# Three chunks of keys in place of four for the local heads: a half key tile whose rounded rows share one stationary with their remainders

## The chip, the cores and the metric

One Trainium2 chip, all 8 NeuronCores, one launch. Each core computes 64 of the 512 rows and writes them; no core waits for another. The metric is the device time in microseconds of the slowest core; less is better. Names of engines: TensorE (PE, matrix products; PEld is its load of the stationary operand), VectorE (DVE), ScalarE (ACT), GpSimd (POOL), and SyncE (SP), whose queue issues nearly all transfers from HBM.

## The reference, cut to what matters

One layer of a transformer trunk on x (512 x 2048, float32): RMSNorm, an input projection whose columns serve three groups of heads, an output projection with residual, then a gated MLP (2 x 5632 wide) with a causal convolution. The change is in group B, eight query heads over two shared key and value heads. A query of chunk c (chunks of 64) sees the keys of the chunks c-1 and c alone:

```
def band(t):
    tc = t.reshape(B, nc, CHUNK, B_KV_HEADS, HEAD_DIM)
    tp = jnp.pad(tc, ((0, 0), (W_CHUNKS - 1, 0), (0, 0), (0, 0), (0, 0)))
    return jnp.concatenate([tp[:, j:j + nc] for j in range(W_CHUNKS)], axis=2)
...
s = jnp.where(valid[None, :, None, None, None, :], s, -jnp.inf)
sink = jnp.broadcast_to(sinks.astype(jnp.float32).reshape(1, 1, B_KV_HEADS, G, 1, 1), s.shape[:-1] + (1,))
p = jax.nn.softmax(jnp.concatenate([s, sink], axis=-1), axis=-1)[..., :-1]
```

A core has 66 query rows: its own 64 and, for the convolution, the 2 ahead of them. These belong to the chunk before, so all its rows together see three chunks, 192 keys.

## The kernel before, in words

The 512 key rows are placed so that the core's own rows are the last ones; they are four tiles ("quarters") t = 0 to 3 of 128 rows. Every x row is held as two fp32r tensors, `acts_hi` (rounded) and `acts_lo` (the remainder). Weights of the first blocks are split likewise: ScalarE rounds a tile of the ring into `w_hi` (step "split", helper line 918), VectorE subtracts and leaves the remainder in `w_lo` (line 1172, both inputs in SBUF). `three` (lines 1444 to 1446) then makes one product from three fp32r ones: hi by hi, hi by lo, lo by hi.

The input projection is a list of 80 half-megabyte tiles (`IN_ORDER`): key block and indexer (tiles 0 to 15), `aq` (16 to 23), `ak` (24 to 31), `bkv` (32 to 39, keys and values of group B), three query blocks `cq`, `bq0`, `bq1` (40 to 63, in plain float32, with two 64-row products side by side in a bank, lines 1466 and 1475), and `xv`/`av` (64 to 79). Then come 32 tiles of the output projection, 176 of the up and gate projection, 88 of the down projection. A tile of `bkv` has two k blocks of 128; for the key quarters t = 2 and 3 each takes three products, twelve to a tile, accumulated in the banks 2 and 3. The local heads thus have 256 keys (`B_KEYS`), the oldest 64 of which are masked for every row.

The order on each engine is one list of steps, written out by `program_steps`. A step stands at a number: the weight tile after whose quarter it comes, by default from the code of `program_steps`, or from the table `PLACES`. Every engine walks the list and issues its part of each step. Small results go through the banks 4, 5 and 6 in turn (`shared_uses`), and a step's PE part waits until the former user of its bank has been read. Steps that matter here: "evac" of `bkv` (ScalarE copies from the banks into `nat`, the keys, and `v_b`, the values, scaled by the row's `rstd1`), "knorm", "kroot", "kscale", "kturn" (norms of keys, their root on GpSimd at line 821, scaling on VectorE at line 1230, transposition on PE at line 1670), "scores" (PE line 1707, VectorE line 1288), "soft", "turn", "mix", "bias_load" and "bias_mask" (tables of biases, GpSimd lines 864 to 890), "xhalf" and "mixedx" (pieces of the `xv` stage; VectorE line 1322).

A weight tile is loaded once its place is free: SP waits in `load_tile` and `load_two` (line 748 for a pair of tiles, 1 MB) for `pair_done`, a count of tiles that PE has finished. Many places open as the keys are done with: at tile 28 and 32, at `KEYS_END` = 40 and at 41.

```
pe.wait_ge(*acc_emptied[b])                      # fresh(b), line 1439
acc_emptied[t] = (in_evac, tiles_evacuated(b, tiles.index(t)))
```

The first product of a block in a bank waits so for the ScalarE copies of the block before. For the first edge rows of `cq` (bank 3, tile 41) this is the last copy of the "evac" of `bkv`.

## Time and profile before

| | |
|---|---|
| median of 3 runs | 662.04 us (660.91 to 662.45) |
| the profiled execution | 662.01 us, of which 660.2 us span on the slowest core (core 3) |
| spans of the 8 cores | 652.0 to 660.2 us |
| busy: PE, DVE, ACT, POOL on core 3 | 621.7, 190.5, 167.3, 55.5 us |
| granted TensorE clock, mean | 0.989 to 1.000 by core |
| moved by DMA | 202.69 MB, mean 307 GB/s |

Time is that of one execution on the slowest core; the span runs from its first to its last instruction. PE is shown busy nearly throughout, and the DMA engines too: which of the two sets the end has to be read stage by stage, from the windows and the chain of waits.

### The profile page before, as it was taken

The numbers are of one execution on the slowest core, as the hardware profiler recorded it, in microseconds if no ns is written. First come the engines' busy times: TensorE is split into PE (matmuls) and PEld (weight loads), VectorE is DVE, ScalarE is ACT, GpSimd is POOL, SyncE is SP. The second block draws the span as 40 slices with busy tenths as digits, with TensorE's granted clock in tenths as the row PEclk, the third lists the DMA queues.
The fourth block names the chain that finished last, engine by engine and source line by source line (L and its number), as shares of the span: only waits on it lengthen the run. The fifth ranks groups of instructions, "written<-read, shape, count | busy, mean of one in ns | idle before, by whom it ended". The sixth has DMA issues, their size and how long they took to land.

```text
span 660.2 us, 7125 instructions; the slowest of 8 cores (652.0 to 660.2 us)
## 1 busy us (share of the span) xinstructions
PE 621.7 (94%) x2794; PEld 284.9 (43%) x2794; DVE 190.5 (29%) x414; ACT 167.3 (25%) x339; POOL 55.5 (8%) x85
## 2 busy tenths in 40 slices
PE   4999999999999999999999999999999999977675
PEld 3877678782238982223333333333333333211111
DVE  3764879844668310040110111011001101000000
ACT  5876742524356530010210111011101100000000
POOL 2000001163533020000000000000000000000000
PEclk9998999999999999999999999999999999989799
DMA  7999946589999999999999999999999999999993
GB/s 214 292 303 325 331 137 244 164 274 285 314 313 308 360 295 329 338 322 341 325 330 329 329 327 335 338 338 338 319 339 335 331 336 341 336 332 333 339 335 129
DMA packets 40907, 202.69 MB, mean 307 GB/s; under 512 B 4848, under 2 KB 11776, under 8 KB 22122
## 3 DMA queue, kind: packets, MB, share of 16 engines
q1 hardware_dynamic: 40170, 200.66, 91.5%
q0 software_dynamic: 704, 1.58, 1.1%
q8 instruction: 22, 0.36, 0.3%
q14 instruction: 11, 0.09, 0.1%
HBM read 201.65 MB, written 0.57 MB: 306 GB/s over the span
## 4 chain that ended last, share of the span: by engine, by line
PE 79%; DMA 14%; DVE 3%; ACT 2%; issue 1%; SPq 0%; DVEq 0%; ACTq 0%
PE bank L1594 23%; PE bank L1459 15%; DMA w_two<-in_w_down 13%; PE bank L1466 8%; PE bank L1444 7%; PE bank L1446 6%; PE bank L1445 6%; PE bank L1475 4%; PE bank L1500 2%; PE bank L1755 2%; PE bank L1617 2%; PE bank L1707 2%; DMA w_raw<-in_w_ckv 1%; DVE w_lo L1172 1%; ACT w_hi L918 1%
## 5 line engine op out<-in xcount | busy, mean ns | idle before, releaser
L1594 PE MATMUL bank<-w_two,x2T 128*66 128x512 f32 x320 | 140.0, 594 | 0.0
L1459 PE MATMUL bank<-w_two,gated 128*64 128x512 f32 x296 | 72.6, 624 | 19.5 <-DMA w_two<-in_w_down 19.5
L1594 PEld LDWEIGHTS bank<-w_two,x2T 128*66 128x66 f32 x320 | 43.3, 138 | 94.7 <-issue 94.6
L1404 DVE SCALAR_TENSOR_TENSOR conv<-bank,conv_par,conv 128x64 f32<-128x64 f32 x88 | 18.9, 277 | 217.2 <-ACT conv L1119 216.8
L1444 PE MATMUL bank<-w_hi,acts_hi 128*128 128x512 f32 (+2 forms) x192 | 73.6, 383 | 1.3 <-DVE w_lo L1172 1.2
L1446 PE MATMUL bank<-w_hi,acts_lo 128*128 128x512 f32 (+2 forms) x192 | 72.1, 375 | 0.0
L1445 PE MATMUL bank<-w_lo,acts_hi 128*128 128x512 f32 (+2 forms) x192 | 72.0, 375 | 0.0
L1459 PE MATMUL bank<-w_two,x2T 128*64 128x512 f32 x288 | 68.1, 602 | 0.0
L1459 PEld LDWEIGHTS bank<-w_two,gated 128*64 128x64 f32 x296 | 19.9, 141 | 70.7 <-DMA w_two<-in_w_down 36.8
L1172 DVE TENSOR_TENSOR w_lo<-w_raw,w_hi 128x1024 fp32r<-128x1024 f32 (+1 forms) x40 | 45.4, 1145 | 12.4 <-ACT w_hi L918 12.3
L918 ACT ACTIVATE w_hi<-w_raw 128x1024 fp32r<-128x1024 f32 (+1 forms) x40 | 38.5, 991 | 29.4 <-PE bank L1446 28.0
L918 ACT ACTIVATE g_nat<-bank,columns 66x512 f32<-66x512 f32 x11 | 7.5, 682 | 144.8 <-PE bank L1594 144.8
L1444 PEld LDWEIGHTS bank<-w_hi,acts_hi 128*128 128x128 f32 (+1 forms) x192 | 35.9, 187 | 13.2 <-DVE w_lo L1172 4.2
L1446 PEld LDWEIGHTS bank<-w_hi,acts_lo 128*128 128x128 f32 (+1 forms) x192 | 35.9, 187 | 7.3
L1445 PEld LDWEIGHTS bank<-w_lo,acts_hi 128*128 128x128 f32 (+1 forms) x192 | 36.0, 188 | 6.2
L1459 PEld LDWEIGHTS bank<-w_two,x2T 128*64 128x64 f32 x288 | 18.3, 136 | 33.9 <-issue 32.2
L918 ACT ACTIVATE d_nat<-bank 128x512 f32<-128x512 f32 (+1 forms) x4 | 2.4, 596 | 106.2 <-PE bank L1459 106.2
L1431 DVE TENSOR_TENSOR resid<-bank,resid 64x512 f32<-64x512 f32 x3 | 2.1, 684 | 79.8 <-PE bank L1759 79.8
L1466 PE MATMUL bank<-w_two,oT 128*64 128x512 f32 x88 | 22.0, 608 | 0.0
L1466 PE MATMUL bank<-w_two,xq_own 128*64 128x512 f32 x88 | 21.8, 607 | 0.0
L1444 PE MATMUL bank<-probs_hi,x_hi 128*128 128x264 f32 x64 | 19.3, 302 | 0.0
L1119 ACT ACTIVATE conv<-bank,conv_par 128x64 f32<-128x64 f32 x44 | 14.2, 402 | 17.4 <-PE bank L1617 17.4
(228 smaller groups left out, 633.5 us busy)
## 6 DMA issues: line engine op xcount, KB each, us to landing
w_two<-in_w_up SPq DMA_DIRECT2D x76, 1024.0 KB, 26.2
w_two<-in_w_down SPq DMA_DIRECT2D x37, 1024.0 KB, 31.2
w_raw<-in_w_in SPq DMA_DIRECT2D x32, 512.0 KB, 17.6
w_two<-in_w_out SPq DMA_DIRECT2D x15, 1024.0 KB, 22.1
w_raw<-in_w_up SPq DMA_DIRECT2D x24, 512.0 KB, 25.6
w_two<-in_w_q SPq DMA_DIRECT2D x11, 1024.0 KB, 7.7
w_two<-in_x_and_v SPq DMA_DIRECT2D x7, 1024.0 KB, 12.7
w_raw<-in_w_down SPq DMA_DIRECT2D x13, 512.0 KB, 31.0
```

Source lines behind the costliest of these rows:

```text
L918: ins = nc.scalar.activation(dst, src, ACT.Copy, scale=scale)
L1119: ins = nc.scalar.activation(conv[:, j, :], heads4(g_bank)[:, j, 0:OWN], ACT.Identity, scale=cp[:, 2:3], bias=cp[:, 3:4])
L1172: v.tensor_tensor(w_lo[slot][:, :, 0:m], w_raw[slot][:, :, 0:m], wide(w_hi[:, i % HI_RING, :, 0:m]), ALU.subtract).then_inc(lo_ready, 1)
L1404: ins = v.scalar_tensor_tensor(conv[:, j, :], window, cp[:, tap:tap + 1], conv[:, j, :], ALU.mult, ALU.add)
L1444: nc.tensor.matmul(o, l_hi, r_hi, start=start, stop=False)
L1445: nc.tensor.matmul(o, l_hi, r_lo, start=False, stop=False)
L1446: return nc.tensor.matmul(o, l_lo, r_hi, start=False, stop=stop)
L1459: ins = nc.tensor.matmul(bank[b][OWN * k:OWN * (k + 1), :], lhs(k), tile_of(i)[:, k, :], start=first, stop=last)
L1466: ins = nc.tensor.matmul(bank[b][OWN * k:OWN * (k + 1), :], own_of(k), tile_of(i)[:, k, :], start=first, stop=last)
L1475: ins = nc.tensor.matmul(bank[b][at:at + stationary.shape[-1], :], stationary, tile_of(i - 1 + n)[:, k, :], start=first, stop=last)
L1500: ins = nc.tensor.matmul(bank[AV_BANK][:, cols], values[:, k, HD * h:HD * (h + 1)], mixed_x[:, (2 * j + k) % MIXED_X_RING, cols], start=j ...
L1594: ins = nc.tensor.matmul(bank[b][0:ROWS, :], x2T[:, 2 * j + part, :], tile_of(i)[:, part, :], start=j == 0 and part == 0, stop=j == PAIRS ...
```

## The change

`B_KEYS` goes from 256 to 192. Quarter 3 (the newest 128 rows) is multiplied as before. Of quarter 2 only the nearer 64 rows are wanted. A new step "near" on GpSimd (place 18) copies their rounded rows and their remainders, for each k block side by side, into `near_rows`: four copies, each 128 partitions by 8 k blocks by 64 rows. A stationary of 128 columns then holds both, and one pass of `w_hi` gives hi by hi in the rows 0 to 63 of bank 2 and lo by hi in the rows 64 to 127; a second product of the 64 rounded rows alone by `w_lo` adds into rows 0 to 63. The halves are added on evacuation: ScalarE copies the upper half to SBUF, VectorE adds, ScalarE scales. The semaphores `xq_ready`, `q_folded` and `q_copied` are now shared with this and have new names. Key tiles, values, transpositions, masks, scores and softmax take 64 + 128 keys. Two GpSimd memsets of masked keys are dropped, a 64-row copy of `rstd1` is added on VectorE, and about 40 places are new.

```
-B_KEYS = 256
+B_KEYS = 3 * CHUNK
+B_TILES = ((2, CHUNK), (3, P))
...
-    ("scores", 0): 41.75, ("scores", 1): 43.75, ("scores", 2): 48, ...
+    ("scores", 0): 43.5, ("scores", 1): 43.75, ("scores", 2): 48, ...
-    ("soft", 0): 43.75, ("soft", 1): 47, ("soft", 2): 48.75, ...
+    ("soft", 0): 44.25, ("soft", 1): 47.5, ("soft", 2): 49.25, ...
-    ("xhalf", 0): 62.5, ("xhalf", 1): 63, ("xhalf", 2): 64.5, ...
+    ("xhalf", 0): 62.25, ("xhalf", 1): 62.75, ("xhalf", 2): 63.75, ("xhalf", 3): 64.5, ...
...
+    put(18, ("near",))
...
+            elif kind == "near":
+                t, rows = B_TILES[0]
+                pool.wait_ge(x_ready, KT)
+                pool.wait_ge(sq_summed, KT // COL_GROUPS)
+                for n, acts in enumerate((acts_hi, acts_lo)):
+                    for half in range(2):
+                        ins = nc.gpsimd.tensor_copy(near_rows[:, HALF_K * half:HALF_K * (half + 1), n, :], acts[:, half, t, :, P - rows:])
+                ins.then_inc(rows_copied, 1)
...
+                if name == "bkv":
+                    (low, rows), (high, _) = B_TILES
+                    act.wait_ge(in_full, full_before[b] + 1)
+                    act.wait_ge(squares_used, norm_no[("knorm", BLOCK["ak"], TT - 1)] + 1)
+                    near = squares[0:rows, :]
+                    copy(near, bank[low][rows:, :], half_copied)
+                    act.wait_ge(pair_done, last)
+                    copy(nat[:, high, 0:256], bank[high][:, 0:256], None, rstd1[:, high:high + 1])
+                    act.wait_ge(half_folded, 1)
+                    copy(nat[0:rows, low, 0:256], near[:, 0:256], None, rstd1_low[0:rows])
+                    copy(v_b[0:rows, 0, :], near[:, 256:], in_evac, rstd1_low[0:rows])
+                    copy(v_b[:, 1, :], bank[high][:, 256:], in_evac, rstd1[:, high:high + 1])
+                    continue
...
+            elif kind == "evac" and step[1] == BLOCK["bkv"]:
+                low, rows = B_TILES[0]
+                dve.wait_ge(half_copied, 1)
+                v.tensor_tensor(squares[0:rows, :], bank[low][0:rows, :], squares[0:rows, :], ALU.add).then_inc(half_folded, 1)
...
+        def local_keys(i, part, first, last):
+
+            j, hi, lo = IN_ORDER[i][1], w_hi[:, i % HI_RING], w_lo[slot_of[i]]
+            (low, n), (high, _) = B_TILES
+            if part == 0:
+                if first:
+                    pe.wait_ge(rows_copied, 1)
+                    fresh(low)
+                    acc_emptied[low] = (in_evac, tiles_evacuated(BLOCK["bkv"], 0))
+                near = [near_rows[:, 2 * j + k] for k in range(2)]
+                nc.tensor.matmul(bank[low][:], near[0].rearrange("p a r -> p (a r)"), hi[:, 0, :], start=first, stop=False)
+                for k in range(2):
+                    nc.tensor.matmul(bank[low][0:n, :], near[k][:, 0, :], lo[:, k, :], start=False, stop=False)
+                ins = nc.tensor.matmul(bank[low][:], near[1].rearrange("p a r -> p (a r)"), hi[:, 1, :], start=False, stop=last)
+                if last:
+                    ins.then_inc(in_full, 1)
+            elif part != 2:
+                k = part // 2
+                if first and k == 0:
+                    fresh(high)
+                    acc_emptied[high] = (in_evac, tiles_evacuated(BLOCK["bkv"], 1))
+                ins = three(bank[high][:], quarter(acts_hi, high, 2 * j + k), quarter(acts_lo, high, 2 * j + k), hi[:, k, :], lo[:, k, :],
+                            first and k == 0, last and k == 1)
+                if k:
+                    ins.then_inc(pair_done, 1)
```

## Rows read from the trace of the kernel before

**Rows 1.** The page: busy time, and the chain by engine.

```profile
PE 621.7 (94%) x2794; PEld 284.9 (43%) x2794; DVE 190.5 (29%) x414; ACT 167.3 (25%) x339; POOL 55.5 (8%) x85
...
PE 79%; DMA 14%; DVE 3%; ACT 2%; issue 1%; SPq 0%; DVEq 0%; ACTq 0%
```

**Rows 2.** The chain in order of time, the tail: start us, us, what.

```profile
547.32 11.94 PE bank L1459 x55
559.25 32.14 DMA w_two<-in_w_down
...
623.08 29.16 DMA w_two<-in_w_down
```

**Rows 3.** Windows of the whole span: busy by engine, PEclk, DMA share, GB/s.

```profile
80.00:100.00 20.00, 20.00 (x88) 15.48 (x87) 14.01 (x23) 7.73 (x11) 0.00 (x0) 1.00 0.50 167
...
240.00:260.00 20.00, 20.00 (x128) 7.71 (x126) 1.08 (x4) 1.39 (x4) 1.43 (x3) 1.00 1.00 321
...
620.00:640.00 20.00, 15.09 (x54) 4.14 (x56) 0.69 (x1) 0.60 (x1) 0.00 (x0) 0.91 0.99 335
```

**Rows 4.** Windows around the end of the keys and the stages behind.

```profile
138.00:153.00 15.00, 15.00 (x77) 9.62 (x78) 5.29 (x8) 4.82 (x10) 9.50 (x12) 1.00 0.75 248
153.00:222.00 69.00, 68.13 (x428) 33.82 (x424) 46.77 (x123) 35.23 (x100) 22.16 (x28) 1.00 1.00 317
222.00:240.00 18.00, 18.00 (x151) 17.87 (x151) 5.33 (x8) 7.96 (x18) 3.27 (x6) 1.00 0.91 317
```

**Rows 5.** Waits of SP's queue, 120 to 150 us: total, times, longest.

```profile
SPq L748 <- PE bank L1446: 27.0, 6, 5.2
```

**Rows 6.** PE's timeline, block bkv and first tiles of cq.

```profile
124.68 0.40 PE L1446 MATMUL bank<-w_hi,acts_lo 128*128 128x512 f32 x1
125.16 0.51 PE L1444 MATMUL bank<-w_hi,acts_hi 128*128 128x512 f32 x1
...
130.62 0.40 PE L1446 MATMUL bank<-w_hi,acts_lo 128*128 128x512 f32 x1
...
144.54 0.39 PE L1446 MATMUL bank<-w_hi,acts_lo 128*128 128x512 f32 x1
...
148.69 1.94 PE L1466 MATMUL bank<-w_raw,xq_own 128*64 128x512 f32 x8
150.56 1.04 PE L1475 MATMUL bank<-w_raw,xq_own 128*2 128x512 f32 x8
```

**Rows 7.** PE's timeline, scores of three local heads, then a wait.

```profile
200.66 1.46 PE L1707 MATMUL bank<-kT_b,qT 128*66 128x256 f32 x6
...
209.00 0.65 PE L1707 MATMUL bank<-kT_b,qT 128*66 128x256 f32 x2 [0.57 <-ACT qT L918]
```

**Rows 8.** Window of the stage in which GpSimd would copy.

```profile
68.00:76.00 8.00, 7.22 (x34) 4.07 (x34) 7.60 (x13) 7.79 (x12) 1.02 (x2) 1.00 1.01 342
```

**Rows 9.** PE's timeline in that stage: a wait for VectorE.

```profile
75.02 0.63 PE L1670 MATMUL bank<-ident,nat 128*128 128x128 f32 x4 [0.62 <-DVE nat L1230]
```

**Rows 10.** GpSimd's timeline: operations that read SBUF.

```profile
68.09 1.01 POOL L821 TENSOR_TENSOR columns<-columns,minus_half 128x4 f32<-128x4 f32 x1
...
124.32 2.16 POOL L869 TENSOR_TENSOR selection<-selection,kmask_ac 66x512 f32<-66x512 f32 x1 [21.60 <-issue]
131.48 0.23 POOL L819 TENSOR_SCALAR columns<-columns 128x32 f32<-128x32 f32 x1 [5.00 <-DVE columns L1224]
131.79 6.31 POOL L821 TENSOR_TENSOR columns<-columns,minus_half 128x32 f32<-128x32 f32 x1
...
139.98 1.38 POOL L880 TENSOR_SCALAR bias<-kmask_ac,columns 66x316 f32<-66x316 f32 x1
...
207.54 1.84 POOL L890 TENSOR_TENSOR bias_b<-bias_b,kmask_ac 66x768 f32<-66x768 f32 x1
```

**Rows 11.** VectorE's timeline beside the operation at 139.98.

```profile
139.34 1.72 DVE L1230 TENSOR_TENSOR nat<-nat,columns 128x512 f32<-128x512 f32 x2
```

**Rows 12.** VectorE's timeline: one form beside the operation at 207.54, and later.

```profile
207.93 1.60 DVE L1313 TENSOR_SCALAR soft_b<-soft_b,columns 66x256 f32<-66x256 f32 x1
...
211.44 0.35 DVE L1313 TENSOR_SCALAR soft_b<-soft_b,columns 66x256 f32<-66x256 f32 x1
```

**Rows 13.** Line 1172 of VectorE, 130 to 139 us: duration ns min/median/max.

```profile
L1172 DVE TENSOR_TENSOR w_lo<-w_raw,w_hi x3: 1226/1228/1276, 131.6 to 134.3; 128x1024 fp32r<-128x1024 f32 x3
```

**Rows 14.** ScalarE's timeline: last two copies of the evacuation of bkv.

```profile
148.97 0.48 ACT L918 ACTIVATE nat<-bank,columns 128x256 f32<-128x256 f32 x1
149.32 0.49 ACT L918 ACTIVATE v_b<-bank,columns 128x256 f32<-128x256 f32 x1
```

**Rows 15.** VectorE's timeline: first operation on scores.

```profile
152.75 0.69 DVE L1288 CUSTOM_DVE_ANT_0 soft<-bank,bias 66x512 f32<-66x512 f32 x1 [0.64 <-PE bank L1707]
```

More of the change, by code:

```diff
@@ L111 @@
 TURNED_BLOCKS = {"cq": 0, "bq0": 2, "bq1": 7}
+FOLDED = ["bkv", *TURNED_BLOCKS]
 EDGE_BANKS = {"cq": 3, "bq0": 1, "bq1": 3}
@@ L696, in norm_source @@
             return natq[0:ROWS, 0:g * w], (g, w), q_ss[0:ROWS, 0:g]
[L697 removed]
+        rows = slice(0, key_rows(b, step[2]))
+        return nat[rows, step[2], 0:g * w], (g, w), k_ss[rows, step[2] * g:(step[2] + 1) * g]
     def every_head(rows, heads, size):
@@ L958, in _ @@
                     copy(natq[0:OWN, :], bank[TURNED_BLOCKS[name]][OWN:, :])
-                    copy(natq[OWN:ROWS, :], bank[EDGE_BANKS[name]][0:HALO, :], q_copied)
+                    copy(natq[OWN:ROWS, :], bank[EDGE_BANKS[name]][0:HALO, :], half_copied)
                     continue
@@ L1055, in _ @@
                     act.wait_ge(shared_full, uses[("mix", 1)][0][2])
+                if group_of(HEAD_ORDER[m]) == "b":
+                    for k, (_, keys) in enumerate(B_TILES):
+                        copy(mixed[g - 2][0:keys, k, m % 4, :], heads4(shared)[0:keys, k, :], pT_ready if k else None)
+                    continue
                 for k in range(0, kts, 2):
-                    copy(mixed[k // 2 if g == 1 else g - 2][:, :, m % 4, :], heads4(shared)[:, k:k + 2, :], pT_ready if k == kts - 2 else None)
+                    copy(mixed[k // 2][:, :, m % 4, :], heads4(shared)[:, k:k + 2, :], pT_ready if k == kts - 2 else None)
             elif kind == "probs":
@@ L1228, in _ @@
                 dve.wait_ge(k_rstd_ready, k_norms.index(b) + 1)
-                view = nat[:, t, 0:g * w].rearrange("p (g w) -> p g w", g=g)
-                v.tensor_tensor(view, view, over(k_rstd[:, t * g:(t + 1) * g], g, w), ALU.mult).then_inc(k_normed, 1)
+                rows = slice(0, key_rows(b, t))
+                view = nat[rows, t, 0:g * w].rearrange("p (g w) -> p g w", g=g)
+                v.tensor_tensor(view, view, over(k_rstd[rows, t * g:(t + 1) * g], g, w), ALU.mult).then_inc(k_normed, 1)
             elif kind == "qscale":
@@ L1549, in mm @@
                 last, m = j == PAIRS - 1, width(i)
+                if name == "bkv":
+                    local_keys(i, part, j == 0, last)
+                    return
                 order = [(t, k) for t in tiles for k in range(2)] if last else [(t, k) for k in range(2) for t in tiles]
@@ L1668, in _ @@
                 pe.wait_ge(k_normed, normed_by[b])
-                for m, t in enumerate(tiles):
-                    ins = nc.tensor.transpose(bank[shared][:, m * P:(m + 1) * P], nat[:, t, j * P:(j + 1) * P], ident[:])
+                first = 0
+                for t in tiles:
+                    rows = key_rows(b, t)
+                    ins = nc.tensor.transpose(bank[shared][:, first:first + rows], nat[0:rows, t, j * P:(j + 1) * P], ident[0:rows, 0:rows])
+                    first += rows
                 ins.then_inc(shared_full, 1)
@@ L1708, in _ @@
             elif kind == "turn":
-                kts = 2 if group_of(HEAD_ORDER[step[1]]) == "b" else TT
                 pe.wait_ge(probs_ready, n)
-                transpose_rows(shared, soft_rows(soft_no[step[1]]), kts).then_inc(shared_full, 1)
+                if group_of(HEAD_ORDER[step[1]]) == "b":
+                    src, first = soft_rows(soft_no[step[1]]), 0
+                    for k, (_, keys) in enumerate(B_TILES):
+                        ins = nc.tensor.transpose(bank[shared][0:keys, k * ROWS:(k + 1) * ROWS], src[0:ROWS, first:first + keys], ident[0:ROWS, 0:ROWS])
+                        first += keys
+                else:
+                    ins = transpose_rows(shared, soft_rows(soft_no[step[1]]), TT)
+                ins.then_inc(shared_full, 1)
             elif kind == "mix":
@@ L1716, in _ @@
                 for k in range(kts):
-                    val = v_c[:, k, :] if g == 1 else v_b[:, k, (g - 2) * HD:(g - 1) * HD]
-                    ins = nc.tensor.matmul(bank[shared][:, 0:4 * ROWS], val, mixed_part(g, k).rearrange("p h r -> p (h r)"), start=k == 0, stop=k == kts - 1)
+                    keys = P if g == 1 else B_TILES[k][1]
+                    val = v_c[:, k, :] if g == 1 else v_b[0:keys, k, (g - 2) * HD:(g - 1) * HD]
+                    ins = nc.tensor.matmul(bank[shared][:, 0:4 * ROWS], val, mixed_part(g, k)[0:keys].rearrange("p h r -> p (h r)"), start=k == 0, stop=k == kts - 1)
                 ins.then_inc(shared_full, 1)
```

52 lines of the change are left out of this document (26 added, 26 removed).

## The prediction

> **What bounds the kernel now.** The page's first lines show PE busy for 621.7 of 660.2 us, and a chain that is 79% PE and 14% DMA [rows 1]. The chain in order of time shows where the 14% lie: from 559 us on it consists of waits for `w_down`, 32.14 us at first and 29.16 us last [rows 2]. So the end is set by transfers, though PE looks full. The windows say since when. The DMA engines are at a share of 0.50 at 80 to 100 us, at 1.00 at 240 to 260 and at 0.99 at 620 to 640 [rows 3]. Between lies the change: 0.75 at 138 to 153 us, 1.00 at 153 to 222, 0.91 at 222 to 240 [rows 4]. From 240 us the transfers run without a pause until the last weights, and the end can only come earlier if they stand earlier in their list at 240 us.
>
> What holds them back before is PE. At 120 to 150 us SP waits 27.0 us in six waits for products of line 1446, that is for tiles that PE must be done with before their places can be loaded [rows 5]. The idle share of the DMA engines is (1 - 0.75) x 15 = 3.8 us at 138 to 153 and (1 - 0.91) x 18 = 1.6 us at 222 to 240 [rows 4]: some 5.4 us that a faster PE could fill. A gain on PE in `bkv` therefore passes to the end up to about 5.4 us, and beyond that not.
>
> **The products of `bkv`.** Sixty products lie between the rows at 130.62 and 144.54 us, so one takes (144.54 - 130.62) / 60 = 0.232 us [rows 6]. A tile goes from 12 to 10, and there are 8 tiles: 16 x 0.232 = 3.71 us less. That a product of 128 columns with two unlike halves, or one of 64 columns, takes the same time I take from the scheme: both stream 512 columns. Gain **3.7**, bounds 3.5 to 3.8.
>
> **The wait at its start.** Before, PE makes three products into bank 2, the third at 124.68, and then waits for bank 3: the next starts at 125.16, 0.48 us later, so 0.25 us late [rows 6]. Now four products go into bank 2 first, and the wait for bank 3 shrinks by one product, at most by what it is. Gain **0.2**.
>
> **Scores and transpositions.** Six records of three heads' scores take 1.46 us [rows 7], 0.24 each and 0.49 a head with 256 keys. With 192 a head loses at most a quarter, 0.12; 8 heads give 0.97 at most. They lie in the `xv` stage, where PE also waits for ScalarE (0.57 us at 209.00 [rows 7]), so part of it turns into waits. Between 0 and 1.0 I take **0.6**. Two key transpositions of 64 rows for 128 give under 0.1 together, taken as **0.1**. Shorter softmax operations on VectorE and ScalarE, and the two dropped memsets, lie beside PE: nothing.
>
> **The four copies on GpSimd.** They stand behind the root that ends at 68.09 + 1.01 = 69.1 us [rows 10]. Nobody waits for them until `bkv` at 124 us, so GpSimd's own time is hidden. But at 68 to 76 us VectorE is busy for 7.60 of 8.00 us, ScalarE for 7.79, and PE for only 7.22 [rows 8]; PE waits there, 0.62 us for the scaling of `nat` [rows 9]. Whatever holds VectorE there holds PE. GpSimd can hold it: the form of line 1313 that takes 0.35 us took 1.60 when it started 0.39 us behind an operation of 1.84 us [rows 10, 12], a delay of 1.25. Yet it does not always: three remainders of line 1172 took 1.226 to 1.276 us, all the while a root of 6.31 us was running, which also reads SBUF [rows 10, 13], and two scalings beside an operation of 1.38 us took 1.72 together [rows 10, 11], the second perhaps 0.4 late. Bounds for the four: nothing (all as beside the root) and 4 x 1.84 x 512 / 768 = 4.9 us (each copy as long for its elements as the operation of 768, and VectorE held throughout). A copy has one input and not two, and VectorE's work there is mostly line 1172, whose rows show no delay; so I take 0.2 to 0.25 a copy, loss **0.9**.
>
> The Trainium skill, "SBUF — State Buffer", section "Who interferes with whom", speaks against the change here: a DVE instruction with two SBUF inputs contends with a GpSimd instruction that reads SBUF, and whichever is first holds the shared pair for its whole instruction. By that rule the loss is the upper bound; the rows at 131.79 do not agree with "whole", the one at 207.93 does.
>
> **The evacuation.** Before, the last copy starts at 149.32 and takes 0.49, done at 149.8; copies follow each other 0.35 us apart [rows 14]. `cq` begins at 148.69 and needs bank 3 at 150.56, 1.87 us later [rows 6]. Now four copies come behind the last product of `bkv`, and ScalarE waits among them for VectorE's addition, about 0.7 us (as the 512-wide row of [rows 15]), some of it behind that product. That is 4 x 0.35 = 1.4, the last copy's own 0.15 more, and 0.2 to 1.2 for the addition and the hand-overs: 1.8 to 2.8 against 1.87. Queued behind ScalarE's wait are only the last two `kT_a` copies, wanted by "scores" 0, 3.5 tiles on. Bounds 0 and 1.0, taken **0.3**, lost at the first edge rows of `cq`.
>
> **The places.** "scores" 0 moves from 41.75 to 43.5, directly ahead of "scores" 1. Four banks' worth of scores then meet three banks, and PE waits for one VectorE operation of 0.69 us [rows 15] in part: bounds 0 and 1.4, taken **0.3**. The table of biases that VectorE needs then is no later than before: its chain hangs on the root at 131.79, not on PE. In the `xv` stage the pieces come up to 0.75 of a tile earlier. The rows show 0.9 us of PE idle in 153 to 222 (69.00 - 68.13 [rows 4]); between 0.9 lost and 0.9 gained I take **0.2** gained.
>
> **The sum.** 3.7 + 0.2 + 0.6 + 0.1 - 0.9 - 0.3 - 0.3 + 0.2 = 3.3 us, within the 5.4 that the transfers can take up. The profiled execution took 662.01 us, of which the span 660.2; the median of the runs is 662.04, so the same. Forecast 662.0 - 3.3 = **658.7 us**. About 0.2% (1.3 us) is what a measurement of this kernel can tell from no change.
>
> **Rivals.**
> 1. GpSimd holds VectorE for whole instructions. For: [rows 12]. Against: [rows 13]. Loss 4.9 in place of 0.9: 662.0 - (4.2 - 4.9) = 662.7 us, no difference. Chance 0.11.
> 2. Slower. The same place, with copies as slow as the operation of 512 that took 2.16 us at 124.32 [rows 10]: 4 x 2.16 = 8.6 lost, 662.0 - 4.2 + 8.6 = 666.4 us. It decides from 4.2 + 1.3 = 5.5 us lost, 1.4 a copy. Against: that operation started while line 1172 ran and may itself have waited; and VectorE has 0.4 us of slack. Chance 0.04.
> 3. The transfers do not follow: PE is 3.3 us ahead but the gaps before 153 us are latencies of single transfers and no lack of places. Then only the 1.6 us at 222 to 240 remain: 660.4 us; if not even these, 662.0. For: the share is 1.00 at 153 to 222, so nothing can be caught up there. Against: SP's 27.0 us of waits [rows 5]. Chance 0.08.
> 4. The `xv` stage absorbs it: the new places fit worse, and PE ends that stage 2 us later than reckoned: 660.7 us. Chance 0.07.
> 5. Forecast: 0.70, by itself 656.6 (all scores gained, no loss to GpSimd, evacuation or banks: 3.7 + 0.2 + 1.0 + 0.1 + 0.2 = 5.2, and 0.2 of scatter) to 660.3.
>
> The range takes in rivals 3 and 4 in most part: 656.6 to 661.3 us. Chance of faster by over 0.2% (below 660.7): 0.70 and two thirds of rivals 3 and 4, and a little of 1: 0.83. Same: 0.13. Slower: 0.04.
>
> **What would show it.** In the profile after: 80 products of lines in `bkv` in about 18.6 us of PE time in place of 96; `cq` starts near 145.6 (before 148.69); four GpSimd copies near 69 us, and PE's start of `ak` at most 1 us later than before; the window that ends `bkv` with a higher DMA share; the chain's tail again waits for `w_down`, from about 556 us. Wrong would be: line 1172 with durations of 1.6 us or more at 69 to 75 us (rivals 1 and 2), or a DMA share at 138 to 153 us that stays at 0.75 while PE is ahead (rival 3).

## The result, and the profile after

| | before | after |
|---|---|---|
| median of 20 runs, on one chip | 662.48 us (660.91 to 665.73) | 660.49 us (658.96 to 691.5) |
| ratio after / before | | 0.9969, 95% interval 0.9958 to 0.9980 |
| profiled execution, its slowest core | 662.01 us, core 3 | 658.96 us, core 5 |
| first `iq_nat` transposition to the first product of the up projection, mean of 8 cores | 226.77 us | 225.46 us |

The change makes the kernel faster, by 0.31%, which is 2.0 us (1.3 to 2.8), where 3.3 was forecast. The 691.5 us is a run in which one die was slow; such runs are left out of every ratio here. The last line is PE's own gain between two fixed pieces of work, read as differences of start times in PE's timeline: 1.3 us. It moves from one execution to the next with what is told of stretch D below; the kernels below are compared by it and by shorter stretches of the same kind.

The page after, busy time and the chain by engine (compare [rows 1]):

```profile
PE 617.6 (94%) x2778; PEld 279.9 (43%) x2778; DVE 190.8 (29%) x416; ACT 168.1 (26%) x348; POOL 59.6 (9%) x87
...
PE 74%; DMA 15%; SPq 5%; DVE 3%; ACT 2%; issue 1%; DVEq 0%; ACTq 0%
```

The tail of the chain in order of time, start and us (compare [rows 2]):

```profile
545.28 15.62 PE bank L1496 x72
561.24 31.40 DMA w_two<-in_w_down
...
620.68 28.53 DMA w_two<-in_w_down
649.26 3.68 PE bank L1496 x16
```

The windows around the change (columns as in [rows 4]):

```profile
138.00:153.00 15.00, 14.96 (x78) 6.85 (x78) 7.14 (x15) 6.81 (x14) 10.54 (x13) 1.00 1.01 328
153.00:222.00 69.00, 67.39 (x427) 36.70 (x424) 45.34 (x118) 35.35 (x109) 20.41 (x23) 0.98 0.97 313
222.00:240.00 18.00, 18.00 (x150) 17.45 (x148) 4.16 (x6) 7.31 (x16) 3.49 (x7) 1.00 0.89 287
```

Sixteen products fewer, and the end is still set by `w_down`. (The 5% of SP's queue in the chain is the issuing of the first transfers, before 35 us, and has nothing to do with the change.) In the first window the DMA engines have gone from a share of 0.75 to 1.01: the transfers took the room that PE made. In the second they are now idle for (1 - 0.97) x 69 = 2.1 us, where before they were not, and PE is idle for 69.00 - 67.39 = 1.6 us where it was 0.9. So PE gains in `bkv` and loses part of it again in 153 to 222 us.

PE's timeline, the block `bkv` and the first tiles behind it:

```profile
123.64 0.39 PE L1537 MATMUL bank<-w_hi,near_rows 128*128 128x512 f32 x1
123.87 0.62 PE L1539 MATMUL bank<-w_lo,near_rows 128*64 128x512 f32 x2
124.32 0.40 PE L1540 MATMUL bank<-w_hi,near_rows 128*128 128x512 f32 x1
124.58 0.50 PE L1481 MATMUL bank<-w_hi,acts_hi 128*128 128x512 f32 x1
...
144.10 1.94 PE L1503 MATMUL bank<-w_raw,xq_own 128*64 128x512 f32 x8
146.02 1.04 PE L1512 MATMUL bank<-w_raw,xq_own 128*2 128x512 f32 x8
...
149.83 3.04 PE L1776 MATMUL bank<-kT_a,qT 64*66 64x512 f32 x8
152.80 1.94 PE L1503 MATMUL bank<-w_two,xq_own 128*64 128x512 f32 x8
```

The four products of a tile into bank 2 follow each other 0.23 us apart, the 64-column ones too, and bank 3 is 0.03 us late where it was 0.25 [rows 6]. The last two rows are the first loss. The scores of two heads take 152.80 - 149.83 = 2.97 us up to the next product, where before the same two heads, each by itself, took 1.01 and 1.00: 0.96 us more.

ScalarE's timeline, the evacuation:

```profile
143.36 0.60 ACT L935 ACTIVATE squares<-bank 64x512 f32<-64x512 f32 x1
143.98 0.47 ACT L935 ACTIVATE nat<-bank,columns 128x256 f32<-128x256 f32 x1
144.71 0.51 ACT L935 ACTIVATE nat<-squares,columns 64x256 f32<-64x256 f32 x1 [0.25 <-DVE squares L1241]
145.12 0.49 ACT L935 ACTIVATE v_b<-squares,columns 64x256 f32<-64x256 f32 x1
145.52 0.45 ACT L935 ACTIVATE v_b<-bank,columns 128x256 f32<-128x256 f32 x1
```

It ends at 145.97, the edge rows of `cq` start at 146.02: 1.92 us behind the start of `cq`, against 1.87 [rows 6]. The wait for VectorE's addition is 0.25 us and not 0.7, since ScalarE copies 256 columns of bank 3 in the meantime.

VectorE, then GpSimd, at the four copies (compare [rows 10] for the root ahead of them):

```profile
67.26 2.77 DVE L1203 TENSOR_TENSOR w_lo<-w_raw,w_hi 128x1024 fp32r<-128x1024 f32 x2 [0.66 <-ACT w_hi L935]
```

```profile
68.12 2.39 POOL L922 CAST near_rows<-acts_hi 128x512 fp32r<-128x512 f32 x2
70.45 2.18 POOL L922 CAST near_rows<-acts_lo 128x512 fp32r<-128x512 f32 x2
```

The two lines with their durations, ns min/median/max:

```profile
L1203 DVE TENSOR_TENSOR w_lo<-w_raw,w_hi x6: 1211/1246/1632, 67.3 to 75.6; 128x1024 fp32r<-128x1024 f32 x6
```

```profile
L922 POOL CAST near_rows<-acts_hi x2: 835/1216/1598, 68.1 to 68.9; 128x512 fp32r<-128x512 f32 x2
L922 POOL CAST near_rows<-acts_lo x2: 618/1118/1618, 70.4 to 71.0; 128x512 fp32r<-128x512 f32 x2
```

One remainder takes 1.63 us, where none of the six before took over 1.23, and two of the copies take 1.60 where the shortest takes 0.62: the two engines wait for each other. The prediction's mark for the rivals 1 and 2, a duration of 1.6 us on this line, is reached, by one instruction.

### The profile page after: what moved, and what is told of

Same layout as the page of the kernel before. It is cut to its first block, busy times and chain, and to the rows that moved or that the text cites. A ratio compares the mean times of both kernels' runs of the same rounds, so it can differ in the third digit from the quotient of the medians.

```text
span 657.2 us, 7107 instructions; the slowest of 8 cores (651.0 to 657.2 us)
## 1 busy us (share of the span) xinstructions
PE 617.6 (94%) x2778; PEld 279.9 (43%) x2778; DVE 190.8 (29%) x416; ACT 168.1 (26%) x348; POOL 59.6 (9%) x87
## 4 chain that ended last, share of the span: by engine, by line
PE 74%; DMA 15%; SPq 5%; DVE 3%; ACT 2%; issue 1%; DVEq 0%; ACTq 0%
PE bank L1660 23%; PE bank L1496 15%; DMA w_two<-in_w_down 13%; PE bank L1503 8%; PE bank L1481 4%; PE bank L1512 4%; PE bank L1483 4%; PE bank L1482 4%; SPq L744 4%; DMA w_raw<-in_w_in 2%; PE bank L1563 2%; PE bank L1831 2%; PE bank L1776 2%; PE bank L1683 1%; DVE w_lo L1203 1%
## 5 line engine op out<-in xcount | busy, mean ns | idle before, releaser
L1481 PE MATMUL bank<-w_hi,acts_hi 128*128 128x512 f32 (+2 forms) x176 | 66.3, 376 | 1.9 <-DVE w_lo L1203 1.8
L1483 PE MATMUL bank<-w_hi,acts_lo 128*128 128x512 f32 (+2 forms) x176 | 64.8, 368 | 0.0
L1482 PE MATMUL bank<-w_lo,acts_hi 128*128 128x512 f32 (+2 forms) x176 | 64.8, 368 | 0.0
L1481 PEld LDWEIGHTS bank<-w_hi,acts_hi 128*128 128x128 f32 (+1 forms) x176 | 32.1, 182 | 13.4 <-DVE w_lo L1203 4.8
L1483 PEld LDWEIGHTS bank<-w_hi,acts_lo 128*128 128x128 f32 (+1 forms) x176 | 32.1, 182 | 6.5
L1482 PEld LDWEIGHTS bank<-w_lo,acts_hi 128*128 128x128 f32 (+1 forms) x176 | 32.2, 183 | 5.4
```

The source lines that it names most:

```text
L1481: nc.tensor.matmul(o, l_hi, r_hi, start=start, stop=False)
L1482: nc.tensor.matmul(o, l_hi, r_lo, start=False, stop=False)
L1483: return nc.tensor.matmul(o, l_lo, r_hi, start=False, stop=stop)
```

## The experiments

Times of different chips differ (before took 662.8, 661.9 and 655.9 us beside these runs), so each is given as a ratio to runs of before on the same chip. The stretches are means of 8 cores, in us: **copies**, first `iq_nat` transposition to first `ak` product; **bkv**, from there to the first `cq` product; **C**, first edge rows of `cq` to the first scores of group C; **D**, first product of `probs_hi` by `x_hi` (the mixing of the x rows) to the first of the output projection, with the first `mixed_x` product about 8 to 9 us behind its start; **PE**, first `iq_nat` transposition to the first up product.

| kernel | copies | bkv | C | D | PE | ratio, 95% interval |
|---|---|---|---|---|---|---|
| before | 9.85 | 73.06 | 28.57 | 44.66 | 226.77 | |
| after | 10.30 | 69.08 | 29.85 | 45.56 | 225.46 | 0.9969 (0.9958 to 0.9980) |
| e1_scores_apart | 10.33 | 69.09 | 29.12 | 45.88 | 225.10 | 0.9953 (0.9933 to 0.9973) |
| e2_copies_early | 9.84 | 69.08 | 29.85 | 46.03 | 225.49 | 0.9970 (0.9953 to 0.9988) |
| e3_full_rows | 10.32 | 69.09 | 29.52 | 44.80 | 224.87 | 0.9966 (0.9943 to 0.9989) |
| e4_mask_first | 10.30 | 69.07 | 29.85 | 45.15 | 225.06 | 0.9969 (0.9943 to 0.9994) |
| e5_three_together | 9.85 | 69.11 | 29.36 | 45.10 | 224.10 | 0.9961 (0.9946 to 0.9977) |
| e7_no_low_by_high | 9.84 | 69.57 | 28.57 | 44.80 | 223.40 | 0.9957 (0.9941 to 0.9973) |
| e9_no_low_by_high_twice | 9.87 | 70.29 | 28.57 | 44.95 | 224.30 | 0.9977 (0.9963 to 0.9990) |
| e8_copies_twice | 12.14 | 70.02 | 29.85 | 45.90 | 228.58 | 1.0047 (1.0029 to 1.0064) |
| e10_xv_places_before | 10.33 | 69.09 | 29.85 | 46.01 | 226.34 | 0.9999 (0.9985 to 1.0013) |
| e11_three_copy_later | 9.84 | 69.08 | 28.79 | 44.36 | 222.95 | 0.9959 (0.9943 to 0.9975) |
| e12_three_and_places | 9.84 | 69.08 | 28.79 | 45.83 | 224.22 | 0.9964 (0.9949 to 0.9978) |
| e6_before_plus_copies | 10.32 | 73.09 | 28.57 | 44.94 | 227.54 | 1.0004 (0.9989 to 1.0018) |

### Scores of the first two heads apart

```diff
-    ("scores", 0): 43.5,  ...  ("soft", 0): 44.25,
+    ("scores", 0): 41.75, ...  ("soft", 0): 43.75,
```

> The changed kernel with 'scores' 0 back at place 41.75 and 'soft' 0 at 43.75. In the trace after, the two heads' scores that stand together take 3.0 us on PE, where two heads apart took 2 x 1.0 before. Theory (PE waits there for a bank that VectorE has not read): the stretch from cq's first edge product to the first score of group C, 29.85 us after and 28.57 before (means of 8 cores), falls by 0.9 to 1.0 us, and the end comes 0.9 us earlier. Rival (the longer stretch comes from the 64-row transpositions and from elsewhere): it falls by less than 0.3 us and the end stays.

Stretch C falls by 0.73 us and the others ahead of it stay. The loss was 0.96 us and not the 0.3 taken: two heads now take 1.0 us each again, but the earlier place brings a short wait, and C is 0.22 us longer by it:

```profile
147.23 1.08 PE L1776 MATMUL bank<-kT_a,qT 64*66 64x512 f32 x4 [0.15 <-issue]
```

That 0.22 is what stays of the growth of C when the edit of the 64-row stationary is made too: 28.79 us in e11 against 28.57 before.

### The copies

```diff
-    put(18, ("near",))
+    put(13, ("near",))
```

> The changed kernel with the four GpSimd copies at place 13, about 51 to 56 us, ahead of the root of the first keys. Theory (they hold VectorE's subtractions for a part of each copy where PE follows VectorE closely): from the first transposition of the indexer's queries to the first product of ak takes 9.85 us as before the change and not 10.30, line 1203 shows no duration over 1.3 us at 66 to 75 us, and the end comes about 0.4 us earlier. Rival (the 0.45 us are scatter between executions, or the moved copies hold up something else): the stretch stays at 10.2 to 10.4 us, or the one before it grows by as much.

The stretch is 9.84 us, that of before: the copies cost 0.46 us at their place and nothing at 13. PE as a whole is no further ahead (225.49 against 225.46 us) and the time isn't told from that of the kernel after, since stretch D is 0.47 longer in this execution, by the steps told of below. Alone, a copy takes 0.61 us (GpSimd, duration ns min/median/max):

```profile
L922 POOL CAST near_rows<-acts_hi x2: 606/606/607, 51.7 to 52.3; 128x512 fp32r<-128x512 f32 x2
L922 POOL CAST near_rows<-acts_lo x2: 611/612/612, 52.8 to 53.4; 128x512 fp32r<-128x512 f32 x2
```

The prediction had 1.84 x 512 / 768 = 1.23 us as the upper price of a copy. That was twice the size. The reverse edit, the four copies in the kernel before:

```diff
+    put(18, ("near",))
+                        linked(nc.gpsimd.tensor_copy(near_rows[...], acts[:, half, 2, :, CHUNK:]))
```

> The kernel before with the four GpSimd copies added at place 18, their result used by nobody. Theory (the copies hold VectorE's four small scalings of nat, and nothing else in the change costs there): first transposition of the indexer's queries to the first ak product 10.3 us as after, against 9.85 before, all other stretches as before; the time 0.45 above before, too little to be told from none. Rival (something else of the change costs those 0.45 us): 9.85 us.

10.32 us: the copies alone make the loss. They hold a remainder and not the scalings that the expectation named. Stretch D is longer too, by 0.28; the section on stretch D says why. More copies tell the theories of the holding apart:

```diff
                 for n, acts in enumerate((acts_hi, acts_lo)):
                     for half in range(2):
+                        linked(nc.gpsimd.tensor_copy(near_rows[...], acts[...]))
+                settle()
+                for n, acts in enumerate((acts_hi, acts_lo)):
+                    for half in range(2):
                         ins = nc.gpsimd.tensor_copy(near_rows[...], acts[...])
```

> The changed kernel with each of the four GpSimd copies made twice at the same place, eight in a row from about 68 to 77 us. Theory (a copy costs VectorE, and through it PE, about 0.12 us, as 0.46 us for four): first transposition of the indexer's queries to first ak product 10.7 to 10.8 us, against 10.3 with four and 9.84 with none there; the remainders' subtractions beside them 0.1 to 0.4 us longer each. Rival 1 (a copy holds VectorE for its whole 1.1 to 1.2 us): 14 us or more. Rival 2 (one unlucky meeting costs it all, the number of copies does not matter): 10.3 as with four.

12.14 us, and 0.9 more in `bkv`: neither my 10.7 nor 14, and the kernel is slower than before. The four extra copies met other operations of VectorE, the scalings of `nat`, and then PE (durations ns, then PE's timeline):

```profile
L1271 DVE TENSOR_TENSOR nat<-nat,columns x4: 691/692/693, 74.7 to 76.5; 128x128 f32<-128x128 f32 x4
```

```profile
77.35 0.71 PE L1742 MATMUL bank<-ident,nat 128*128 128x128 f32 x4 [2.50 <-DVE nat L1271]
```

In the kernel after, with no copy beside them, the same four take 0.28 us each:

```profile
L1267 DVE TENSOR_TENSOR nat<-nat,columns x4: 278/279/279, 73.6 to 74.2; 128x128 f32<-128x128 f32 x4
```

So each scaling waits 0.41 us, as the one remainder did (1.632 us against the 1.218 that is the median of line 1172 before, at 66 to 76 us). They start (76.5 - 74.7) / 3 = 0.6 us apart, which is the length of one copy: copy and scaling take turns. A short operation paid here per copy what a long one paid, so beside this batch of copies the many short operations cost most. The Trainium skill, "SBUF — State Buffer", section "Who interferes with whom", says that a DVE instruction with two SBUF inputs contends with a GpSimd instruction that reads SBUF, and that the shared pair is an exclusive lock. The 0.41 us of five instructions, and the copies of 1.60 us beside remainders of 1.22 us (0.61 + 1.0), agree with it; that a copy and a scaling together take 0.6 and not 0.61 + 0.28 shows that not all of a recorded duration is held.

### The 64-row stationary

```diff
-                    ins = nc.tensor.transpose(bank[shared][:, first:first + rows], nat[0:rows, t, ...], ident[0:rows, 0:rows])
+                    ins = nc.tensor.transpose(bank[shared][:, first:first + P], nat[:, t, ...], ident[:])
...
-                    keys = P if g == 1 else B_TILES[k][1]
+                    keys = P
...
+                    copy(v_b[rows:, 0, :], bank[high][rows:, 256:], None, 0.0)
```

> The changed kernel with the products of values and probabilities and the key transpositions of the near tile over all 128 rows (the value rows 64 to 127 are set to zero by one ScalarE copy), the rest unchanged. Theory (a stationary of 64 rows between ones of 128 is not loaded in advance): each 'mix' of the local heads takes 0.89 us again in place of 1.28, each pair of key transpositions 0.35 in place of 0.46, together 1.0 us less on PE from cq to the output projection. Rival (the time goes to the wait for the last probabilities, which the rows put on the mix): 'mix' starts later and ends when it ended, and the stretch from the first av product to the output projection stays at 37.0 us.

Full rows are faster than half ones: 0.33 us in stretch C and 0.8 in D behind the first `mixed_x` product (35.6 us on the cores without a fall of the clock, where after has 36.4), though the new ScalarE copy costs 0.29 at the edge rows of `cq`. The transpositions stand in C, the mixing of values in D. PE's timeline of the kernel after, then of this one, at one of the two places where values are mixed for four query heads (before had the 1.05 as well). It is one product per key tile, and the trace records each as two:

```profile
212.06 1.35 PE L1794 MATMUL bank<-mixed,v_b 64*128 64x264 f32 x4
213.25 1.90 PE L1563 MATMUL bank<-mixed_x,w_two 128*128 128x66 f32 x16
```

```profile
213.39 1.05 PE L1794 MATMUL bank<-mixed,v_b 128*128 128x264 f32 x4
214.28 1.90 PE L1564 MATMUL bank<-mixed_x,w_two 128*128 128x66 f32 x16
```

From the start of the four records to what follows it is 1.19 us with two stationaries of 64 rows and then two of 128, and 0.89 with 128 alone. Also, the first of them starts 0.1 us later behind the products ahead. Twice 0.3 + 0.1 is the 0.8 of stretch D. The loads say where the time goes. PEld after, then before:

```profile
211.58 0.20 PEld L1776 LDWEIGHTS bank<-kT_b,qT 128*66 128x66 f32 x2
212.06 0.29 PEld L1794 LDWEIGHTS bank<-mixed,v_b 64*128 64x128 f32 x2 [0.28 <-issue]
212.70 0.30 PEld L1794 LDWEIGHTS bank<-mixed,v_b 128*128 128x128 f32 x2 [0.34 <-issue]
```

```profile
214.33 0.85 PEld L1718 LDWEIGHTS bank<-mixed,v_b 128*128 128x128 f32 x4
```

The first load begins with the first product and not 0.2 us ahead of it, as before (loads from 214.33, products from 214.54), and there is a pause in front of the 128-row ones: where the stationary changes between 128 and 64 rows, the load isn't hidden behind the product ahead. Not every change of rows does this: the load at 211.58 follows one of 66 rows for `soft_b` without a pause. Why 64 rows differ from 66 no run here shows.

### Stretch D: who meets the masks

```diff
+    ("bias_mask", 5, 0): 64,
```

> The changed kernel with the masking of the last bias table placed ahead of the last query root on GpSimd (place 64 for 69.5). In the trace after, an operation of 66x1 elements on VectorE that takes 0.15 us elsewhere takes 1.77 us beside this masking, and PE then idles 1.19 us. Theory (GpSimd's masking holds VectorE): no such operation over 0.5 us at 200 to 207 us, the stretch from the first av product to the output projection falls from 37.0 us by 0.6 to 1.5 us. Rival (the masking only moves on to hold something else, or delays the root for the last queries): it falls by less than 0.3 us or grows.

Behind the first `mixed_x` product D falls by 1.1 us, ahead of it D grows by 0.7, so that D gains 0.4 in all, and the time is not told from that of the kernel after. Core by core D takes steps. Before it is 44.6 or 44.7 us on all eight; after it is 44.4 on core 3, 45.5 or 45.6 on cores 1, 2, 4 and 7, and 45.9 or 46.0 on cores 0, 5 and 6. Three things make the steps. The first is on every core: GpSimd's mask of the second bias table, a VectorE operation behind it, and PE, here on core 5:

```profile
203.16 2.01 POOL L899 TENSOR_TENSOR bias_b<-bias_b,kmask_ac 66x768 f32<-66x768 f32 x1
203.42 1.77 DVE L1345 TENSOR_TENSOR columns<-columns 66x1 f32<-66x1 f32 x1
...
205.88 0.40 PE L1782 MATMUL bank<-ident,soft_b 66*64 66x66 f32 x2 [1.19 <-DVE soft_b L1350]
...
206.86 0.15 DVE L1345 TENSOR_TENSOR columns<-columns 66x1 f32<-66x1 f32 x1
```

An operation of one column takes 1.77 us because the mask came 0.26 ahead of it; 3.4 us later the same takes 0.15. Before, the same meeting [rows 10, 12] did not reach PE; PE waited there 0.57 us for ScalarE instead [rows 7]. The edit puts a wait of 0.42 us for `qT` in its place: behind the first `mixed_x` product seven cores need 35.7 us, where core 3 after needs 36.4; on the eighth the clock falls. Ahead of that product the moved mask holds a remainder `w_lo` on two cores, and PE waits 1.0 us behind it; six cores meet the first mask, told of next, where four did.

The second is on cores 1, 2, 4 and 7, the mask of the first table against `probs_lo`, here on core 1:

```profile
192.32 2.96 DVE L1354 TENSOR_TENSOR probs_lo<-mixed_a,probs_hi 128x528 fp32r<-128x528 f32 x2 [1.74 <-ACT probs_hi L935]
192.50 2.21 POOL L899 TENSOR_TENSOR bias_b<-bias_b,kmask_ac 66x768 f32<-66x768 f32 x1
...
195.34 0.39 PE L1481 MATMUL bank<-probs_hi,x_hi 128*128 128x264 f32 x1 [1.14 <-DVE probs_lo L1354]
```

and on the same core before, where the last `probs_lo` comes ahead of the mask:

```profile
195.34 0.70 DVE L1317 TENSOR_TENSOR probs_lo<-mixed_a,probs_hi 128x528 fp32r<-128x528 f32 x1
195.86 1.89 POOL L890 TENSOR_TENSOR bias_b<-bias_b,kmask_ac 66x768 f32<-66x768 f32 x1
```

This mask waits for a transfer of the table (GpSimd is idle for 2.4 us until it lands on core 1), so its time isn't set by PE's place alone: of the kernels made from before, e6 and e7 have the meeting on one core of eight and e9 on none; those made from after have it on four to seven. That the change makes it more frequent is seen by these counts alone; no edit here takes it away. Where the mask meets the first `probs_lo` and not the second, PE waits for it just ahead of D, so that D looks short on that core: on core 3 of e3, core 7 of e11 and cores 5 and 6 of e10.

The third is on cores 0, 5 and 6: behind the wait of 1.19 us the granted clock falls. Windows of core 3, then of core 5:

```profile
206.00:208.00 2.00, 2.00 (x19) 1.95 (x18) 1.85 (x9) 0.62 (x5) 0.00 (x0) 1.00 0.95 254
```

```profile
206.00:208.00 2.00, 2.00 (x9) 1.75 (x9) 1.93 (x8) 0.70 (x4) 0.00 (x0) 0.50 0.98 291
208.00:210.00 2.00, 2.00 (x16) 1.97 (x14) 0.86 (x5) 0.74 (x4) 0.00 (x0) 0.73 0.98 360
```

The same wait, and one core goes on at 2.4 GHz and the other at 1.2 for about 3 us, which costs 38.0 - 36.4 = 1.6 us. Why it falls on one core and not on the other stays open. In e6 the 0.28 us are one core with the first mask's meeting and another on which the clock falls behind the 0.57 us that before had too. The mean adds up: 44.4 + (4 x 1.1 + 3 x 1.55) / 8 = 45.5 against 45.56 measured.

That the places of this stage are to blame was the next idea:

```diff
-    ("xhalf", 0): 62.25, ("xhalf", 1): 62.75, ("xhalf", 2): 63.75, ("xhalf", 3): 64.5, ...
+    ("xhalf", 0): 62.5, ("xhalf", 1): 63, ("xhalf", 2): 64.5, ...
-    ("mixedx", 0): 64.5, ("mixedx", 1): 65, ...
+    ("mixedx", 0): 65.25, ...
```

> The changed kernel with the places of the xv stage (xhalf, mixedx, the softmaxes 8 to 11, the transposition 9, scores 12) as in the kernel before; all else changed. From the first mixed row's product to the first output product before took 44.66 us (mean of 8 cores), the changed kernel 45.56 though its scores are shorter. Theory (the new places put VectorE's small operations where GpSimd masks the bias tables): this stretch about 44.9 us (44.66, 0.8 more for the 64-row products, 0.6 less for scores), scores of the first local heads 3.0 us after the stretch begins on every core, in place of 3.0 to 4.5; the time 0.7 below after. Rival (the places are not to blame, the 64-row products alone are): 45.4 to 45.6 us as after.

It fell: with the places of before D is 46.0 us, longer than with the new ones, and the kernel is no faster than before. The mean of D alone would not show it, as it was 46.0 in e2 too; the rest of the 0.9 us by which PE is later lies just ahead of D. PE then waits 0.57 us for `qT` and 0.47 us for `soft_b`, and even the two cores that met the mask ahead of D need 44.7 and 44.8, where the best of after needs 44.4. The new places belong to the gain.

### Does the end follow PE?

```diff
+                    if name == "bkv" and t == 2:
+                        nc.tensor.matmul(bank[t][:, 0:m], quarter(acts_hi, t, 2 * j + k), w_hi[...], start=..., stop=False)
+                        ins = nc.tensor.matmul(bank[t][:, 0:m], quarter(acts_hi, t, 2 * j + k), w_lo[...], start=False, stop=last and k == 1)
```

> The kernel before, with the 16 products of quarter 2's remainders by the rounded weights left out in bkv; nothing else (this leaves that part of the keys' and values' precision out). Theory (product price 0.232 us, and the transfers follow PE): first ak product to first cq product 69.35 us against 73.06, PE 3.7 us earlier all the way to the up products, the time 3.7 us below before (ratio 0.9944), DMA share near 1.00 at 135 to 150 us. Rival (transfers follow only in part): PE gains 3.7 at cq, and the end 1.6 or less; the up products start less than 2 us earlier.

PE 3.4 us ahead, the time 2.8 us (1.8 to 3.9) below before, DMA shares of 0.98 and 0.97 in the windows that had 0.75 and 0.91:

```profile
138.00:153.00 15.00, 15.00 (x83) 8.13 (x83) 6.67 (x14) 6.34 (x14) 10.32 (x12) 1.00 0.98 322
...
222.00:240.00 18.00, 18.00 (x153) 17.80 (x153) 4.16 (x6) 7.30 (x16) 3.49 (x7) 1.00 0.97 306
```

The end follows. The same with `t >= 2` was to pass the bound of 5.4 us:

> As the one before, with the same products of quarter 3 left out as well, 32 in all. Theory (a gain of PE passes to the end up to the 5.4 us for which the DMA engines are idle in 138 to 153 and 222 to 240 us, and no further): first ak to first cq product 65.6 us against 73.06, so 7.4 us less, but the time only 5.4 us below before (ratio 0.992), with waits of PE for weights, or a longer wait for w_down at the end, making the 2 us up. Rival A (the transfers are tied to PE all along, and the idle share is no bound): 7.4 us below before, ratio 0.989. Rival B (only the idle share at 222 to 240 counts): 1.6 us, ratio 0.998.

None of the three: the time, 1.5 us below before (0.7 to 2.4), is the number of rival B, but PE is only 2.5 us ahead, since `bkv` takes 70.5 us on seven cores and 68.8 on one, and not 65.6. PE meets the scaling of `ak`'s keys, which waits for GpSimd's root until 137.4 us:

```profile
140.55 0.63 PE L1674 MATMUL bank<-ident,nat 128*128 128x128 f32 x4 [2.86 <-DVE nat L1230]
```

That wait makes the 68.8; on the other seven the granted clock falls behind it (0.50 to 0.65 at 140.8 to 143.5 us) and makes the 70.5. In e7 the stretch is 0.2 us longer than reckoned, for another reason: with two products ahead of it in place of three, the first product into bank 3 has to wait for the bank, and PE is idle for 0.33 us. So sixteen products are about what can be taken out of this block, since 68.8 us is only 0.3 less than the 69.1 after; what more is removed is waited for there. The bound of 5.4 us was not reached by any run and stays open.

### Together

e1, e2 and e3 in one, the ScalarE copy with factor 0 put behind the two `v_b` copies:

```diff
                     copy(v_b[:, 1, :], bank[high][:, 256:], in_evac, rstd1[:, high:high + 1])
+                    copy(v_b[rows:, 0, :], rstd1[rows:, 0:1].to_broadcast([rows, 2 * HD]), None, 0.0)
```

> The changed kernel with the three single edits that each gave a stretch back: the first two heads' scores apart again, the copies at place 13, and full 128-row transpositions and products for the older key tile (their 64 extra value rows zeroed by one ScalarE copy, now behind the two v_b copies and no longer among them). Theory (the losses are independent and add): first transposition of the indexer's queries to the first ak product 9.84 us (10.3 after), first edge row of cq to the first scores of group C 28.8 (29.85 after; 0.73 from the first, 0.33 from the third edit), first cq product to its first edge row 1.92 as after (2.21 with the copy in front), mixed rows to output products 36.2 (37.0 after); PE 2.3 us earlier than after at the first up product, the time 2.3 us below after, some 658.2 on a chip where before is 662.5, ratio 0.9935. Rival (the stage in front of the output is set by VectorE and GpSimd, so earlier pieces only wait there): the mixed rows' stretch grows by what the earlier ones save, and the time is at most 1 us below after.

Stretch C is 29.36 and not 28.8. Behind that copy stand the last `kT_a` copies, and PE waits for them:

```profile
145.97 1.08 PE L1776 MATMUL bank<-kT_a,qT 64*66 64x512 f32 x4 [0.72 <-issue]
```

The copy moved on, behind the copies of the first query block:

```diff
                     copy(natq[OWN:ROWS, :], bank[EDGE_BANKS[name]][0:HALO, :], half_copied)
+                    if name == "cq":
+                        copy(v_b[CHUNK:, 0, :], rstd1[CHUNK:, 0:1].to_broadcast([CHUNK, 2 * HD]), None, 0.0)
```

> As the three edits together, but with the ScalarE copy that zeroes the 64 extra value rows moved from behind the two v_b copies to behind the copies of the first query block's rows, so that it stands no longer in front of the kT_a copies. Theory (that copy made PE wait 0.57 us longer for kT_a at the first scores): first edge row of cq to the first scores of group C 28.8 us, against 29.36 with the copy in front and 29.85 after; all other stretches as there; the time 0.5 below it, 3.3 below before (ratio 0.995). Rival (the gains of the first two heads' scores and of the 128-row transpositions overlap): 29.3 to 29.4 us again.

28.79 us, as reckoned, and PE is 2.5 us ahead of the kernel after, 3.8 ahead of before; D is 43.6 on four cores, those with neither the first mask's meeting nor a fall of the clock. Its time is 2.7 us (1.6 to 3.7) below before on its chip, 0.6 less than its expectation says. The interval takes in that of the kernel after, so that it beats it is shown for PE, not for the time. The places of before on top:

> The two before together: three edits with the late copy, and the xv places as in the kernel before; the candidate for the best version. Theory (all independent): first mixed row's product to first output product 44.1 us (44.9 less 0.8 for the 128-row products), first edge row of cq to the first scores of group C 28.8, copies' loss gone (9.84); from the first transposition of the indexer's queries to the first up product 222.4 to 222.8 us, against 226.8 before and 225.5 after; the time 4.0 below before (ratio 0.994), since the DMA share in front of 240 us leaves room for it. Rival (the transfers give back only about 3 us): PE 4 us earlier at the up products, the time 3 below before and a longer last wait for w_down.

Worse by 1.5 us in D, and so not at the 44.1 us expected; its best cores need 44.5 where those of e11 need 43.6, 0.9 more, the price of the places. The time isn't told from that of the version without them; by PE's stretch, 1.3 us shorter, that one is to keep.

## Why the prediction was off by more than a third

The forecast was 3.3 us, measured were 2.0 (1.3 to 2.8), and PE's own stretch gained 1.3. By its steps:

- **What bounds the kernel: right as far as it was tried.** The last 90 us are mostly waits for `w_down` again, and the transfers follow PE: at 138 to 153 us the idle 3.8 us are gone. PE's gain and the time go together over the runs: -3.8 and -2.7 (e11), -3.4 and -2.8 (e7), -2.5 and -1.5 (e9), -1.3 and -2.0 (after), -0.4 and -0.1 (e10), +0.8 and +0.3 (e6), +1.8 and +3.1 us (e8), and the others too, each time to within 1.4 us. The bound of 5.4 us was not tried. The chain was to enter the waits from about 556 us and does so from 561; it ends 3 us earlier all the same.
- **Products and the wait at their start, 3.7 and 0.2: right.** 73.06 - 69.08 = 3.98 us.
- **Copies, 0.9 taken: 0.46.** The mechanism taken for unlikely is the one that runs showed, each engine waits for the other, but a copy is 0.61 us long and not 1.23, and only 0.41 us of waiting fell on VectorE's one remainder. The length was wrong, taken from a 66-row operation with two inputs. The expectation of e6 named the scalings of `nat`; in the kernel after they are untouched (0.279 us) and it is a remainder that waits.
- **Evacuation, 0.3 taken: 0.05.** ScalarE's wait for the addition is 0.25.
- **Scores 0 beside scores 1, 0.3 taken: 0.96.** This is the first half of the term "places"; its bounds, 0 and 1.4, hold it. That PE waits for banks there, as was said, fits, but no line here names the releaser. e1 gets only 0.73 of it back, as the earlier place costs 0.22.
- **Transpositions, a gain of 0.1: a loss of 0.33.** The step that failed: the mechanism and not only the size. The term counted rows, and the halves cost their hidden loads.
- **The mixing of values: not in the sum at all,** though the change takes 64 rows there too. It costs 0.8 us, by the same mechanism.
- **Scores of the local heads and the `xv` stage, 0.6 and 0.2 gained: lost on the way.** D grew by 0.90. Of that the 64-row products are 0.8. The core with neither the second nor the third step shows the gain, 44.4 us with these products, and 43.6 without them on four cores of e11, against 44.66: 1.06 where 0.8 was forecast, and that with the wait of 1.19 us in it; but seven of eight cores lose another 1.1 to 1.6 us, to the first mask or to the clock, 1.1 in the mean: the largest single part of the miss. That is rival 4, at about half its 2 us, through GpSimd's masks and the clock behind the wait. The places are not to blame. The best cores need 44.5 us with the places of before (e12) and 43.6 with the new ones (e11), both on full rows, against 44.66 before: so the shorter scores alone gave 0.2 and not 0.6, as PE waits for `qT` and `soft_b` there, and the places gave 0.9 where 0.2 was taken. The 1.06 us is near the 0.8 by two errors that cancel.

By the measured terms: 3.98 - 0.46 - 0.05 - 0.96 - 0.33 - 0.90 = 1.3 us for PE, as measured. That the time came out inside the stated range is in part luck: the copies and the evacuation cost 0.7 us less than taken, which made up for a part of what the stationaries, the masks and the clock cost. Rival 1 was right in that GpSimd and VectorE wait for each other and wrong in the price; rival 3, by which only the 1.6 us at 222 to 240 pass on, is refuted by e7, with 1.8 us at the least. Why the time fell by 2.0 where PE gained 1.3 can't be settled: the interval holds both.

## What to carry to other kernels

A stationary of 64 rows wasn't cheaper between ones of 128: its load comes out from behind the product, and a zeroed full one is faster. Price a GpSimd operation by its measured length alone, and by how many VectorE operations that it can hold come while it runs: here those with two SBUF inputs, and a scaling by a column [rows 12]. Put a batch where VectorE doesn't set PE's pace. And where a gain on PE shifts it against work that hangs on a transfer, look at every core: the loss comes in steps, on some cores and not on others, and a mean of 1.1 us was 1.6 on three of them.

## What the hardware showed that I had not expected

**The halves.** A product on 64 rows and one on 128 took 1.19 us, two on 128 rows 0.89. The two pairs of key transpositions, each of one tile of 64 rows and one of 128, took 0.46 us each up to the next product, against 0.37 and 0.32 with full rows.

**The clock after a pause.** In e8 PE stood still for 2.50 us for VectorE. The windows, the pause and what follows (columns as in [rows 3]):

```profile
74.00:77.35 3.35, 0.85 (x4) 0.29 (x3) 3.35 (x6) 1.48 (x3) 3.07 (x4) 1.00 1.00 328
77.35:81.00 3.65, 3.65 (x12) 2.98 (x13) 3.65 (x4) 1.63 (x2) 0.00 (x0) 0.56 1.02 328
```

The granted clock fell to about half, the 1.2 GHz level, for most of the 3.65 us behind the pause; products came 0.43 us apart in place of 0.23. It did so on six cores, whose stretch `bkv` is 70.2 to 70.6 us, and not on two with 69.1, though nothing in that stretch was changed. Over the kernels made from after that have the wait of about 1.2 us in D, 24 of 56 cores show it; behind the 2.5 us six of eight, behind the 2.86 us of e9 seven of eight; but so do 3 of 32 cores behind the 0.57 us of before, e6, e7 and e9. A wait of PE can so cost more than twice its length, which no term of the sum had.
